# Sharing the expert adds differently between VectorE and TensorE, and the final squares on ScalarE

## The chip, the cores and the metric

The kernel runs on one core of one Trainium2 chip. The metric is the device time of one execution in microseconds (us), the median of several. TensorE is called PE in the profile, VectorE DVE, ScalarE ACT, GpSimd POOL and SyncE SP.

## What is computed

One step of a one-layer streaming encoder. The layer mixes tokens with an RWKV recurrence (8 heads of 64) and a window attention, projects the result back, and then sends each token through PEER experts: product keys pick 16 of 16,384 one-neuron experts for each of 8 heads, so each token has 128 experts.

```
x = x + concat(rwkv_out, attn_out) @ w_out
q = rms_norm(x) @ w_q -> s1, s2 against key1, key2
v1, i1 = top_k(s1, 16); v2, i2 = top_k(s2, 16)
best_s, pos = top_k(v1 + v2, 16)          # 16 experts per head
gate = softmax(best_s)
act  = gelu(einsum('thed,td->the', down[expert], t))
x = x + einsum('the,thed->td', gate * act, up[expert])
y = rms_norm(x, norm_final_g)
```

D is 1024, everything is fp32. There are 1024 prompt tokens and 8 x 16 sample tokens.

## The kernel before

The 1152 tokens are nine tiles of 128, tile 0 being the sample tokens. For a tile, each of its 128 expert slots is one indirect gather by GpSimd (L1628) of 128 rows of 8 KB (down and up side by side), 1 MB in all, into one of `RING` = 12 buffers. On a slot then work: VectorE with the dot (L1683), ScalarE with gelu (L1639) and the gate's scale (L1642), and last the add of the up row times its coefficient. The add exists in two kinds. A V add is one VectorE instruction (L1693) into `x2`. A P add is two matmuls (L1669, four records in the trace) with a diagonal matrix that ScalarE makes (L1649); it accumulates in two PSUM banks. When a tile's slots are through, `last` sums `x2` and the banks (L1702), squares, takes the root, and scales by the reciprocal and the gain. The gather of a slot waits until the add of the slot twelve before has freed the buffer.

The experts of tile t run beside the mixing and routing of tile t+1. Each engine's program is written out mark by mark: 71 marks in a tile's mixing and routing, marks 7 to 11 lora and factors, 12 to 16 the five iterations of the recurrent solve, 17 to 25 the state maps, 26 to 28 group norm, 29 to 38 attention, 39 to 42 `w_out`, 43 to 47 queries, 48 to 71 top-k. At each mark an engine first gives out its share of slots, `slots.upto(m)`. `STAGES` is the table that says how many: each row is (last mark, slots, share of V adds), and `stage_tables` turns the shares into a list of V slots by summing them up. Tile 0 has a table of its own, `FIRST`. A dot comes at its slot's mark, a V add one mark later (`ADD_LAG`), a P add two marks later (`PE_LAG`). The last slots of a tile run in the first seven marks of the next turn (`Turn`), where they stand as marks 72 to 77; at mark 7 `last` follows. The experts of the last tile run alone.

Of the kernel before, what the change touches and what calls it, by code (L numbers as in the profile page):

```python
# [10 lines left out]
ALU = mybir.AluOpType  # L11
ACT = mybir.ActivationFunctionType
AX = mybir.AxisListType

P = 128
D = 1024
# [35 lines left out]
DVE_LINKS = 30  # L52
DVE_LINKS_SAMPLE = 46
ROUTE_LINKS = 41
END_LINKS = 4

class Signal:
# [39 lines left out]
def prepare(nc, A, C, W, spare, p_sample, ps):  # L98

    with ExitStack() as ctx:
# [134 lines left out]
        def _(pe):  # L236
# [39 lines left out]

BEGIN, LAST, END = 6, 7, MARKS + 4
STAGES = ((6, 2, 0.2), (7, 4, 0.2),
          (16, 19, 0.7),
          (25, 14, 0.6),  # L280
          (28, 8, 0.3),
          (38, 21, 0.4),
          (42, 9, 0.7),
          (47, 16, 0.8),
          (51, 4, 0.3),
          (59, 8, 0.0),
          (67, 11, 0.0),
# [165 lines left out]
def mix_and_route(nc, A, C):  # L453
# [4 lines left out]
    with ExitStack() as ctx:  # L458
# [3 lines left out]
        def flag(name, per=1, first=None):  # L462
            return Signal(ctx, nc, name, per, first)
# [181 lines left out]
        sums_read = flag("sums_read")  # L645
        ssq2_ready = flag("ssq2_ready")
        std2_ready = flag("std2_ready")
        y_ready = flag("y_ready")
        y_stored = flag("y_stored", 16)
        gain_f_in = flag("gain_f_in", 16)  # L650
# [796 lines left out]
        with ExitStack() as own:  # L1447
# [69 lines left out]
            @block.gpsimd  # L1517
            def _(pool):
                for i in range(SPLITS):
                    g, u = divmod(i, PROMPT_TILES)  # L1520
                    at = g * PG
                    n = min(PG, P_RWKV - at)
                    moved, kept = split[:, i % 2, 0, 0:n], split[:, i % 2, 1, 0:n]
                    if u == 0:
                        if g:
                            pool.wait_ge(split_ready.sem, 2 * i)
                        pool.dma_start(mu_part[:, 0:n], row(A["mu"])[:, at:at + n].to_broadcast([P, n])).then_inc(mu_in.sem, 16)
                        pool.wait_ge(mu_in.sem, 16 * (g + 1))
                    pool.wait_ge(proj_copied.sem, i + 1)
                    if i >= 2:  # L1530
                        pool.wait_ge(split_stored[i % 2].sem, 32 * (i // 2))
                    pool.tensor_tensor(moved, pbuf[:, i % 3, 0:n], mu_part[:, 0:n], ALU.mult).then_inc(split_ready.sem, 1)  # L1532
                    pool.wait_ge(split_ready.sem, 2 * i + 1)
                    pool.tensor_tensor(kept, pbuf[:, i % 3, 0:n], moved, ALU.subtract).then_inc(split_ready.sem, 1)
                    pool.wait_ge(split_ready.sem, 2 * i + 2)
                    pool.dma_start(A["p_moved"][1 + u * P:1 + u * P + P, at:at + n], moved).then_inc(split_stored[i % 2].sem, 16)
                    pool.dma_start(A["p_kept"][u * P:u * P + P, at:at + n], kept).then_inc(split_stored[i % 2].sem, 16)
                for n in range(2):
                    pool.wait_ge(split_stored[n].sem, 32 * (SPLITS // 2))
# [53 lines left out]
        with ExitStack() as own:  # L1593
            def sb2(name, shape, dt=F32):
                return own.enter_context(nc.sbuf_tensor("ex_" + name, shape, dt))
# [7 lines left out]
            }  # L1603
            gain_f = part(pqk, D, (D,))
            coef = sb2("coef", [P, SLOTS])
            diag = sb2("diag", [P, DIAGS, P])
            kept = sb2("w_kept", [P, len(W_KEPT), D])
            rows = sb2("rows", [P, RING, 2 * D])
# [23 lines left out]
            def experts_scalar(act, t):  # L1632
                gate = gates[:, t % 2, :, :].rearrange("p h k -> p (h k)")

                def coefficients(slots):

                    for s in slots:
                        act.wait_ge(dotted.sem, dotted.due(t, s + 1))
                        act.activation(coef[:, s:s + 1], coef[:, s:s + 1], ACT.Gelu).then_inc(gelued.sem, 1)  # L1639
                    for s in slots:  # L1640
                        act.wait_ge(gelued.sem, gelued.due(t, s + 1))
                        act.activation(coef[:, s:s + 1], coef[:, s:s + 1], ACT.Copy, scale=gate[:, s:s + 1])\  # L1642
                           .then_inc(coefs.sem, 1)
                    for s in slots:
                        if s in on_pe(t):
                            n = on_pe(t).index(s)
                            act.wait_ge(coefs.sem, coefs.due(t, s + 1))
                            act.wait_ge(pe_used.sem, pe_used.due(t, n + 1))
                            act.activation(diag[:, diags.due(t, n) % DIAGS, :], ident[:, :], ACT.Copy, scale=coef[:, s:s + 1])\  # L1649
                               .then_inc(diags.sem, 1)  # L1650

                def last():
                    act.wait_ge(ssq2_ready.sem, ssq2_ready.due(t, 1))
                    act.activation(stat[:, 3:4], stat[:, 3:4], ACT.Sqrt).then_inc(std2_ready.sem, 1)

                return Experts(t, (coefficients, 0), last=last)

# [17 lines left out]
            def experts_vector(dve, t):  # L1675
                x2, tn = x2_of(t), tn_of(t)

                def dots(slots):
                    for s in slots:
                        g = t * SLOTS + s  # L1680
                        r = g % RING
                        dve.wait_ge(row_in[r].sem, 16 * (g // RING + 1))
                        dve.tensor_tensor_reduce(out=down[:, r, :], in0=down[:, r, :], in1=tn[:, :],  # L1683
                                                 scale=1.0, scalar=0.0, op0=ALU.mult, op1=ALU.add,
                                                 accum_out=coef[:, s:s + 1]).then_inc(dotted.sem, 1)

                def add(slots):
                    for s in slots:
                        if s in on_vector(t):
                            n, r = on_vector(t).index(s), (t * SLOTS + s) % RING  # L1690
                            dve.wait_ge(coefs.sem, coefs.due(t, s + 1))
                            dve.wait_ge(dve_used.sem, dve_used.due(t, n + VECTOR_CREDIT))
                            dve.scalar_tensor_tensor(out=x2[:, :], in0=up[:, r, :], scalar=coef[:, s:s + 1],  # L1693
                                                     in1=x2[:, :], op0=ALU.mult, op1=ALU.add)\
                               .then_inc(dve_used.sem, 1)

                def last():

                    link = Link(dve, end_link, t)
                    dve.wait_ge(dve_used.sem, dve_used.due(t, len(on_vector(t)) + VECTOR_CREDIT))  # L1700
                    dve.wait_ge(pe_used.sem, pe_used.due(t, len(on_pe(t)) + DIAGS))
                    link.hold(dve.tensor_tensor(x2[:, :], x2[:, :], banks(6, 2), ALU.add), sums_read)  # L1702
                    link(dve.tensor_tensor_reduce(out=tn[:, :], in0=x2[:, :], in1=x2[:, :], scale=1.0, scalar=0.0,
                                                  op0=ALU.mult, op1=ALU.add, accum_out=stat[:, 2:3]))
                    dve.tensor_scalar(stat[:, 3:4], stat[:, 2:3], 1.0 / D, RMS_EPS, ALU.mult, ALU.add)\
                       .then_inc(ssq2_ready.sem, 1)
                    dve.wait_ge(std2_ready.sem, std2_ready.due(t, 1))
                    link(dve.reciprocal(stat[:, 3:4], stat[:, 3:4]))
                    dve.wait_ge(gain_f_in.sem, 16 * (min(t, T - 1) + 1))
                    link(dve.scalar_tensor_tensor(out=x2[:, :], in0=x2[:, :], scalar=stat[:, 3:4], in1=gain_f,  # L1710
                                                  op0=ALU.mult, op1=ALU.mult))
                    dve.sem_inc(y_ready.sem, 1)
                    link.close()

                return Experts(t, (dots, 0), (add, ADD_LAG), last=last)
# [53 lines left out]

            @block.vector  # L1770
            def _(dve):
                dve.memset(S[:, :, :], 0.0)
                dve.sem_inc(dve_used.sem, VECTOR_CREDIT)
                dve.sem_inc(tile_end.sem, 1)
                ahead = None
                for t in range(T):
                    experts = experts_vector(dve, t)
                    slots = Turn(ahead, experts)
                    dve.wait_ge(tile_end.sem, tile_end.due(t + 1, 0))
                    mix_vector(dve, t + 1, m, slots)  # L1780
                    route_vector(dve, t + 1, slots)
                    dve.sem_inc(tile_end.sem, 1)
                    slots.upto(MARKS)
                    ahead = experts
                ahead.finish()
                experts_vector(dve, T).alone()
# [112 lines left out]
```

## Time and profile before

| what | value |
|---|---|
| median of 3 runs | 3831.85 us (3828.9 to 3833.67) |
| the profiled execution's own time, and its span | 3838.85 us, 3837.1 us |
| PE, DVE, ACT, POOL busy | 77%, 75%, 32%, 40% |
| bytes moved | 1409 MB, mean 367 GB/s |
| mean granted clock of PE | 0.871 of full |
| PE L1669, P adds | 1388.6 us |
| DVE L1683, dots | 1378.7 us |
| DVE L1693, V adds | 653.4 us |

### The profile page before, as it was taken

The numbers are of one execution on the slowest core, as the hardware profiler recorded it, in microseconds if no ns is written. First come the engines' busy times: TensorE is split into PE (matmuls) and PEld (weight loads), VectorE is DVE, ScalarE is ACT, GpSimd is POOL, SyncE is SP. The second block draws the span as 40 slices with busy tenths as digits, with TensorE's granted clock in tenths as the row PEclk, the third lists the DMA queues.
The fourth block names the chain that finished last, engine by engine and source line by source line (L and its number), as shares of the span: only waits on it lengthen the run. The fifth ranks groups of instructions, "written<-read, shape, count | busy, mean of one in ns | idle before, by whom it ended". The sixth has DMA issues, their size and how long they took to land.

```text
span 3837.1 us, 42718 instructions
## 1 busy us (share of the span) xinstructions
PE 2951.4 (77%) x13712; PEld 1731.3 (45%) x13712; DVE 2896.3 (75%) x5915; ACT 1221.1 (32%) x3831; POOL 1539.6 (40%) x1323
## 2 busy tenths in 40 slices
PE   7999978778767886787778876877787778776546
PEld 4655636444543554354526452635263536352112
DVE  2221548789969886988798879887978799789785
ACT  2212132424322432343233323332424243323223
POOL 1333124334433443344334433543334334435544
PEclk9999988898889888988888889978978889888769
DMA  8324469999999999999999999999999999999998
GB/s 269 104 94 160 144 244 410 417 425 369 399 425 408 377 383 425 408 380 408 425 403 371 396 425 390 376 426 422 381 366 412 420 374 397 426 425 382 427 427 373
DMA packets 239124, 1409.31 MB, mean 367 GB/s; under 512 B 27427, under 2 KB 52771, under 8 KB 91430
## 3 DMA queue, kind: packets, MB, share of 16 engines
q0 software_dynamic: 170784, 1223.91, 77.3%
q1 hardware_dynamic: 57046, 164.97, 11.2%
q10 hardware_dynamic: 11072, 17.70, 1.3%
q8 instruction: 110, 1.80, 0.2%
q14 instruction: 112, 0.92, 0.1%
HBM read 1373.56 MB, written 34.17 MB: 367 GB/s over the span
## 4 chain that ended last, share of the span: by engine, by line
DVE 31%; PE 23%; DMA 20%; issue 7%; ACT 3%; POOL 2%; DVEq 0%; POOLq 0%; PEldq 0%
DMA ex_rows<-experts,mx_expert 19%; DVE ex_rows L1683 12%; PE mx_ps L1669 9%; DVE mx_acc L1693 5%; POOL ex_rows L1628 2%; DMA mx_ex<-w_out 2%; PE mx_ps L1076 2%; PE mx_ps L1083 2%; PE mx_ps L1040 1%; PE mx_ps L1079 1%; DVE mx_pqb L1434 1%; DVE mx_fac L1435 1%; PE mx_ps L1312 1%; DVE mx_pqb L1432 1%; PE mx_ps L1186 1%
## 5 line engine op out<-in xcount | busy, mean ns | idle before, releaser
L1628 POOL DMA_INDIRECT ex_rows<-experts,mx_expert x1152 | 1408.1, 1222 | 1919.6 <-PE mx_ps L1669 996.9
L1669 PE MATMUL mx_ps<-ex_rows,ex_diag 128*128 128x512 f32 x2572 | 1388.6, 682 | 440.9 <-ACT ex_diag L1649 433.3
L1683 DVE CUSTOM_DVE_ANT_0 ex_rows<-ex_rows,mx_acc 128x1024 f32<-128x1024 f32 x1152 | 1378.7, 1223 | 363.2 <-DMA ex_rows<-experts,mx_expert 342.0
L1669 PEld LDWEIGHTS mx_ps<-ex_rows,ex_diag 128*128 128x128 f32 x2572 | 517.3, 216 | 1160.1 <-issue 1153.1
L1639 ACT ACTIVATE ex_coef<-ex_coef 128x1 f32<-128x1 f32 x1152 | 223.3, 201 | 1924.4 <-DVE ex_coef L1683 1922.8
L1693 DVE SCALAR_TENSOR_TENSOR mx_acc<-ex_rows,ex_coef,mx_acc 128x1024 f32<-128x1024 f32 x509 | 653.4, 1284 | 25.8 <-ACT ex_coef L1642 11.8
L1492 PE MATMUL mx_ps<-pj_w,pj_hT 128*128 128x432 f32 x768 | 293.9, 541 | 5.5 <-ACT mx_acc L1505 4.7
L1642 ACT ACTIVATE ex_coef<-ex_coef,mx_gate 128x1 f32<-128x1 f32 x1152 | 282.5, 284 | 10.8
L1649 ACT ACTIVATE ex_diag<-cn_ident,ex_coef 128x128 f32<-128x128 f32 x643 | 242.5, 394 | 10.3
L1492 PEld LDWEIGHTS mx_ps<-pj_w,pj_hT 128*128 128x128 f32 x768 | 147.3, 195 | 138.6 <-issue 135.9
L1532 POOL TENSOR_TENSOR st_split<-mx_acc 128x432 f32<-128x432 f32 (+1 forms) x40 | 40.5, 1013 | 260.4 <-ACT mx_acc L1505 222.6
L1337 PE MATMUL mx_ps<-mx_arT,mx_fac 128*128 128x128 f32 x736 | 115.4, 327 | 12.7 <-ACT mx_arT L1266 10.0
L1337 PEld LDWEIGHTS mx_ps<-mx_arT,mx_fac 128*128 128x128 f32 x736 | 111.2, 241 | 17.1 <-ACT mx_arT L1266 13.0
L1040 PE MATMUL mx_ps<-mx_arT,mx_bkT 64*128 64x256 f32 x288 | 73.9, 500 | 52.8 <-ACT mx_bkT L730 52.8
L878 DVE TENSOR_TENSOR mx_p_cur<-mx_p_cur,mx_ps 128x1024 f32<-128x1024 f32 x44 | 53.7, 1220 | 70.1 <-PE mx_ps L1083 70.1
L1328 PE MATMUL mx_ps<-cn_keysT,mx_pqk 128*128 128x128 f32 x288 | 46.8, 314 | 76.0 <-ACT mx_pqk L1271 73.6
L1683 DVE DVE_READ_ACCUMULATOR2_ANT ex_coef<- 128x1 f32 x1152 | 94.3, 82 | 0.0
L1040 PEld LDWEIGHTS mx_ps<-mx_arT,mx_bkT 64*128 64x128 f32 x288 | 56.6, 248 | 78.7 <-ACT mx_bkT L730 58.6
L1639 ACT ACT_TABLE_LOAD x66 | 84.7, 1283 | 12.2 <-DVE ex_coef L1683 10.3
L1505 ACT ACTIVATE mx_acc<-mx_ps,pj_rstd 128x432 f32<-128x432 f32 x48 | 29.7, 619 | 156.2 <-PE mx_ps L1492 153.0
L1328 PEld LDWEIGHTS mx_ps<-cn_keysT,mx_pqk 128*128 128x128 f32 x288 | 40.6, 218 | 85.1 <-ACT mx_pqk L1271 80.2
L1312 PE MATMUL mx_ps<-mx_ex,mx_arT 128*128 128x512 f32 x144 | 67.4, 600 | 10.8 <-DMA mx_ex<-w_out 10.8
(321 smaller groups left out, 3706.4 us busy)
## 6 DMA issues: line engine op xcount, KB each, us to landing
mx_fac<-w_q SPq DMA_DIRECT2D x46, 512.0 KB, 12.8
mx_ex<-w_out SPq DMA_DIRECT2D x36, 512.0 KB, 9.7
mx_ex<-w_q SPq DMA_DIRECT2D x36, 512.0 KB, 19.0
ex_rows<-experts,mx_expert POOLq DMA_INDIRECT x1152, 14.7
proj_rows<-mx_acc ACTq DMA_DIRECT2D x48, 216.0 KB, 1.9
mx_p_cur<-w_q SPq DMA_DIRECT2D x19, 512.0 KB, 15.1
mx_xs<-w_q SPq DMA_DIRECT2D x19, 512.0 KB, 17.0
mx_fac<-w_out SPq DMA_DIRECT2D x18, 512.0 KB, 15.2
```

The costliest lines, as they stand in the source:

```text
L1040: last = pe.matmul(ps[:, first + q // 2, (q % 2) * 256:(q % 2) * 256 + 256], left[half(o), q, :], arT[half(o), q, :], start=True, stop=True)
L1312: last = pe.matmul(bank(2 + n), aT[:, k, :], w[:, n * 512:(n + 1) * 512], start=k == 0, stop=k == KC - 1)
L1328: last = pe.matmul(ps[:, g, j * P:(j + 1) * P], s12[:, 4 * g + j, :], keysT[:, j % 2, :], start=True, stop=True)
L1337: last = pe.matmul(ps[:, 2 + g, j * P:(j + 1) * P], w[:, k, :], aT[:, k, :], start=k == 0, stop=k == KC - 1)
L1492: last = pe.matmul(ps[:, PROJECTION_BANK[i], 0:PG], W["hT"][:, u, k, :], W["w"][:, g % 2, k, :], start=k == 0, stop=k == KC - 1)
L1628: pool.indirect_dma_start(rows[:, g % RING, :], None, A["experts"], bass.IndirectOffsetOnAxis(expert[:, t % 2, s:s + 1], 0))\
L1639: act.activation(coef[:, s:s + 1], coef[:, s:s + 1], ACT.Gelu).then_inc(gelued.sem, 1)
L1642: act.activation(coef[:, s:s + 1], coef[:, s:s + 1], ACT.Copy, scale=gate[:, s:s + 1])\
L1649: act.activation(diag[:, diags.due(t, n) % DIAGS, :], ident[:, :], ACT.Copy, scale=coef[:, s:s + 1])\
L1669: last = pe.matmul(bank(6 + c), diag[:, diags.due(t, n) % DIAGS, :], up[:, r, c * 512:(c + 1) * 512], start=n == 0, stop=n == len(on_pe(t) ...
L1683: dve.tensor_tensor_reduce(out=down[:, r, :], in0=down[:, r, :], in1=tn[:, :], scale=1.0, scalar=0.0, op0=ALU.mult, op1=ALU.add, accum_out ...
L1693: dve.scalar_tensor_tensor(out=x2[:, :], in0=up[:, r, :], scalar=coef[:, s:s + 1], in1=x2[:, :], op0=ALU.mult, op1=ALU.add)\
```

## The change

Two things. The shares of V adds in `STAGES` change for five ranges of marks: less in marks 8 to 16 and 17 to 25, more in 29 to 38, 39 to 42 and 43 to 47. And the squares' sum at a tile's end, with the scale by 1/D and the epsilon, is done by ScalarE in place of VectorE.

```diff
-END_LINKS = 4
+END_LINKS = 3
 STAGES = ((6, 2, 0.2), (7, 4, 0.2),
-          (16, 19, 0.7),
-          (25, 14, 0.6),
+          (16, 19, 0.45),
+          (25, 14, 0.4),
           (28, 8, 0.3),
-          (38, 21, 0.4),
-          (42, 9, 0.7),
-          (47, 16, 0.8),
+          (38, 21, 0.7),
+          (42, 9, 0.9),
+          (47, 16, 0.9),
           (51, 4, 0.3),
...
+            eps = sb2("eps", [P, 1])
...
                 def last():
+                    act.wait_ge(sums_read.sem, sums_read.due(t, 1))
+                    act.activation(tn_of(t)[:, :], x2_of(t)[:, :], ACT.Square, accum_out=stat[:, 2:3])\
+                       .then_inc(ssq2_ready.sem, 1)
+                    if t == 0:
+                        act.wait_ge(eps_ready.sem, 1)
                     act.wait_ge(ssq2_ready.sem, ssq2_ready.due(t, 1))
-                    act.activation(stat[:, 3:4], stat[:, 3:4], ACT.Sqrt).then_inc(std2_ready.sem, 1)
+                    act.activation(stat[:, 3:4], stat[:, 2:3], ACT.Sqrt, bias=eps[:, :], scale=1.0 / D)\
+                       .then_inc(std2_ready.sem, 1)
...
                     link.hold(dve.tensor_tensor(x2[:, :], x2[:, :], banks(6, 2), ALU.add), sums_read)
-                    link(dve.tensor_tensor_reduce(out=tn[:, :], in0=x2[:, :], in1=x2[:, :], scale=1.0, scalar=0.0,
-                                                  op0=ALU.mult, op1=ALU.add, accum_out=stat[:, 2:3]))
-                    dve.tensor_scalar(stat[:, 3:4], stat[:, 2:3], 1.0 / D, RMS_EPS, ALU.mult, ALU.add)\
-                       .then_inc(ssq2_ready.sem, 1)
                     dve.wait_ge(std2_ready.sem, std2_ready.due(t, 1))
...
+                dve.memset(eps[:, :], RMS_EPS).then_inc(eps_ready.sem, 1)
```

By the table, tiles 1 to 8 have 58 V adds and 70 P adds where they had 57 and 71. Through mark 26 there are eight V adds fewer and eight P adds more; in marks 29 to 47 there are ten V adds more and nine P adds fewer. Mark 47 has three V adds where it had two, the V add at mark 70 goes and one at mark 72 comes. Slot 127 is a P slot now. Marks 9, 11, 12, 15, 16, 17, 20 and 23 have a P add more. Tile 0 keeps its table. Line numbers behind L648 are one higher in the changed kernel, the P add is L1677 there, gelu, scale and diagonal are L1641, L1644 and L1651, the squares L1656 and the root L1661.

Three places in the program's order. The first is TensorE at the end of one tile and in the products of the next (`L1024` is a sum by a constant, `L1033` transposes, `L1040` to `L1061` are products of the factors, `L1076` starts the solve). Before:

```order
L1024 MATMUL mx_ps<-cn_rc,mx_sa 128x8 x4
L1669 MATMUL mx_ps<-ex_rows,ex_diag 128x512 x12
L1033 MATMUL mx_ps<-cn_ident,mx_fac 128x128 x16
L1669 MATMUL mx_ps<-ex_rows,ex_diag 128x512 x4
L1040 MATMUL mx_ps<-mx_arT,mx_bkT 128x256 x8
L1669 MATMUL mx_ps<-ex_rows,ex_diag 128x512 x2
L1040 MATMUL mx_ps<-mx_arT,mx_bkT 128x256 x8
L1669 MATMUL mx_ps<-ex_rows,ex_diag 128x512 x2
L1054 MATMUL mx_ps<-mx_bkT,mx_arT 128x128 x8
L1669 MATMUL mx_ps<-ex_rows,ex_diag 128x512 x2
L1061 MATMUL mx_ps<-mx_xs,mx_pqk 128x64 x8
L1076 MATMUL mx_ps<-mx_pqb,mx_ex 128x128 x8
```

After:

```order
L1025 MATMUL mx_ps<-cn_rc,mx_sa 128x8 x4
L1677 MATMUL mx_ps<-ex_rows,ex_diag 128x512 x14
L1034 MATMUL mx_ps<-cn_ident,mx_fac 128x128 x16
L1677 MATMUL mx_ps<-ex_rows,ex_diag 128x512 x4
L1041 MATMUL mx_ps<-mx_arT,mx_bkT 128x256 x8
L1677 MATMUL mx_ps<-ex_rows,ex_diag 128x512 x4
L1041 MATMUL mx_ps<-mx_arT,mx_bkT 128x256 x8
L1677 MATMUL mx_ps<-ex_rows,ex_diag 128x512 x2
L1055 MATMUL mx_ps<-mx_bkT,mx_arT 128x128 x8
L1677 MATMUL mx_ps<-ex_rows,ex_diag 128x512 x4
L1062 MATMUL mx_ps<-mx_xs,mx_pqk 128x64 x8
L1677 MATMUL mx_ps<-ex_rows,ex_diag 128x512 x2
```

The batch that ends a tile has seven adds for six (two matmuls each), and three more adds stand between the products and the solve.

The second is TensorE at the end of the solve; `L1083` adds a power to the product, `L1091` is the first of the work behind the solve. Before:

```order
L1083 MATMUL mx_ps<-mx_p_cur,mx_fac 128x128 x8
L1076 MATMUL mx_ps<-mx_fac,mx_ex 128x128 x8
L1083 MATMUL mx_ps<-mx_p_cur,mx_fac 128x128 x8
L1669 MATMUL mx_ps<-ex_rows,ex_diag 128x512 x2
L1083 MATMUL mx_ps<-mx_p_cur,mx_fac 128x128 x8
L1091 MATMUL mx_ps<-mx_pqb,mx_p_cur 64x128 x8
```

After:

```order
L1084 MATMUL mx_ps<-mx_p_cur,mx_fac 128x128 x8
L1677 MATMUL mx_ps<-ex_rows,ex_diag 128x512 x2
L1077 MATMUL mx_ps<-mx_fac,mx_ex 128x128 x8
L1084 MATMUL mx_ps<-mx_p_cur,mx_fac 128x128 x8
L1677 MATMUL mx_ps<-ex_rows,ex_diag 128x512 x4
L1084 MATMUL mx_ps<-mx_p_cur,mx_fac 128x128 x8
L1677 MATMUL mx_ps<-ex_rows,ex_diag 128x512 x2
L1092 MATMUL mx_ps<-mx_pqb,mx_p_cur 64x128 x8
```

Three more P adds stand here, one of them between the last product and `L1092`, where there was none.

The third is ScalarE at a tile's end, with its table loads. Before:

```order
L1642 ACTIVATE ex_coef<-ex_coef,mx_gate 128x1 x2
L1649 ACTIVATE ex_diag<-cn_ident,ex_coef 128x128 x2
L1654 ACT_TABLE_LOAD
L1654 ACTIVATE mx_stat<-mx_stat 128x1
L1639 ACT_TABLE_LOAD
L1639 ACTIVATE ex_coef<-ex_coef 128x1 x4
```

After:

```order
L1644 ACTIVATE ex_coef<-ex_coef,mx_gate 128x1 x2
L1651 ACTIVATE ex_diag<-cn_ident,ex_coef 128x128 x2
L1656 ACTIVATE mx_acc,mx_stat<-mx_acc 128x1024
L1661 ACT_TABLE_LOAD
L1661 ACTIVATE mx_stat<-mx_stat,ex_eps 128x1
L1641 ACT_TABLE_LOAD
L1641 ACTIVATE ex_coef<-ex_coef 128x1 x4
```

The squares need no load of their own; the load for the root stands between the squares and the root.

## Rows read from the trace of the kernel before

**Rows 1.** Windows, one per tile: length, DVE busy in dots, PE clock, DMA share, GB/s.
```profile
905.90:1278.80 372.90, 153.44 (x256) 0.87 0.97 397
1278.80:1654.70 375.90, 153.29 (x257) 0.86 0.97 399
1654.70:2026.20 371.50, 153.26 (x256) 0.87 0.98 403
2026.20:2402.70 376.50, 153.43 (x256) 0.86 0.97 398
2402.70:2774.20 371.50, 153.35 (x256) 0.88 0.99 406
2774.20:3153.10 378.90, 153.50 (x257) 0.84 0.96 393
3153.10:3522.50 369.40, 153.36 (x257) 0.88 0.99 405
```

**Rows 2.** Windows: length, busy PE, PEld, DVE, ACT, POOL, PE clock, DMA share, GB/s.
```profile
1729.00:1765.40 36.40, 29.89 (x396) 20.07 (x396) 34.64 (x55) 9.97 (x39) 19.10 (x16) 0.99 0.95 386
2101.10:2143.50 42.40, 36.44 (x396) 24.38 (x396) 34.88 (x56) 10.08 (x39) 17.23 (x16) 0.84 0.87 354
2846.10:2894.70 48.60, 42.62 (x396) 29.15 (x396) 34.94 (x56) 10.09 (x39) 18.00 (x16) 0.72 0.83 319
2282.00:2376.00 94.00, 68.55 (x227) 33.55 (x225) 89.97 (x313) 29.44 (x96) 34.69 (x33) 0.95 1.01 415
```

**Rows 3.** Timeline of TensorE at the solve's end, three tiles (idle before in brackets).
```profile
1729.12 1.58 PE L1091 MATMUL mx_ps<-mx_pqb,mx_p_cur 128*64 128x128 f32 x16 [3.82 <-DVE mx_p_cur L878]
1734.25 1.94 PE L1669 MATMUL mx_ps<-ex_rows,ex_diag 128*128 128x512 f32 x4
...
2101.22 1.65 PE L1091 MATMUL mx_ps<-mx_pqb,mx_p_cur 128*64 128x128 f32 x16 [3.82 <-DVE mx_p_cur L878]
2109.68 3.51 PE L1669 MATMUL mx_ps<-ex_rows,ex_diag 128*128 128x512 f32 x4
...
2846.22 2.46 PE L1091 MATMUL mx_ps<-mx_pqb,mx_p_cur 128*64 128x128 f32 x16 [3.82 <-DVE mx_p_cur L878]
```

**Rows 4.** The list of waits: us in total, times, longest.
```profile
POOL ex_rows L1628 <- PE mx_ps L1669: 996.9, 346, 12.8
```

**Rows 5.** Timeline of VectorE at mark 47 of one tile.
```profile
2282.07 1.23 DVE L1683 CUSTOM_DVE_ANT_0 ex_rows<-ex_rows,mx_acc 128x1024 f32<-128x1024 f32 x1 [2.54 <-DMA ex_rows<-experts,mx_expert]
2290.63 2.69 DVE L1693 SCALAR_TENSOR_TENSOR mx_acc<-ex_rows,ex_coef,mx_acc 128x1024 f32<-128x1024 f32 x2
2293.24 0.87 DVE L1368 MAX8 mx_y<-mx_pqk 128x8 f32<-128x128 f32 x4
```

**Rows 6.** Timeline of VectorE at mark 70 of one tile.
```profile
1998.08 1.28 DVE L1693 SCALAR_TENSOR_TENSOR mx_acc<-ex_rows,ex_coef,mx_acc 128x1024 f32<-128x1024 f32 x1 [0.60 <-ACT ex_coef L1642]
```

**Rows 7.** Timeline of TensorE at a tile's end and in the first solve iteration.
```profile
2021.20 10.55 PE L1669 MATMUL mx_ps<-ex_rows,ex_diag 128*128 128x512 f32 x24
...
2067.30 2.70 PE L1076 MATMUL mx_ps<-mx_pqb,mx_ex 128*128 128x128 f32 x16 [2.80 <-ACT mx_p_cur L737]
```

**Rows 8.** Timeline of VectorE at the same tile's end.
```profile
2031.86 1.22 DVE L1702 TENSOR_TENSOR mx_acc<-mx_acc,mx_ps 128x1024 f32<-128x1024 f32 x1 [2.07 <-PE mx_ps L1669]
...
2034.96 0.16 DVE L1708 RECIPROCAL mx_stat<-mx_stat 128x1 f32<-128x1 f32 x1 [0.27 <-ACT mx_stat L1654]
```

**Rows 9.** Timeline of ScalarE, in the projections and at a lora step.
```profile
11.90 1.06 ACT L197 ACTIVATE pj_squares<-pj_x_in 128x1024 f32<-128x1024 f32 x1 [4.74 <-DMA pj_x_in<-x]
12.86 0.19 ACT L197 ACTIVATION_READ_ACCUMULATOR pj_squares<-pj_x_in 128x1 f32 x1
...
2006.89 1.28 ACT L717 ACT_TABLE_LOAD   x1
2008.18 0.21 ACT L717 ACTIVATE mx_small<-mx_small 128x8 f32<-128x8 f32 x1
```

**Rows 10.** Timeline of GpSimd behind the solve of the tile at 1729.
```profile
1737.50 1.45 POOL L1628 DMA_INDIRECT ex_rows<-experts,mx_expert  x1 [6.49 <-issue]
```

More of the change, by code:

```diff
@@ L647, in mix_and_route @@
         std2_ready = flag("std2_ready")
+        eps_ready = flag("eps_ready")
         y_ready = flag("y_ready")
```

## The prediction

> **What bounds the kernel now.** I read the windows first, then the timelines at the places where they differ, then the list of waits. The windows view cut from first dot to first dot shows seven steady tiles of 369 to 379 us, with the transfer engines at a share of 0.96 to 0.99 [rows 1]. So transfers are near their limit, and what is left per tile is the few per cent in which they have nothing to do. Where are these? In the stretch of the state maps, marks 17 to 25, and around the tile's end. The same work takes 36.4 us in one tile, 42.4 in the next and 48.6 in another [rows 2], and the rate falls from 386 to 354 and 319 GB/s. What differs is the granted clock, 0.99, 0.84 and 0.72. The reader is to see how a slow TensorE makes transfers idle: GpSimd may gather into a buffer only after the add of twelve slots before, and 996.9 us of its idle time end with an add on TensorE [rows 4]. An add there takes 1.94 us at the full clock and 3.51 at the lower of the two levels [rows 3].
>
> From mark 47 to the tile's end VectorE sets the pace of the gathers: in the fourth stretch of [rows 2] it is busy 89.97 of 94.00 us, and each dot or add that is late there frees its buffer late. The transfers still show a share of 1.01 in it, so the ring has some slack; the debt is paid at the next place where the ring runs empty, behind the solve. I therefore take a tile's period as the length of this chain, from mark 47 over the tile's end to the last stall behind the solve, and a transfer-bound rest of fixed length. What delays the chain counts in full; what delays VectorE between marks 29 and 46 costs nothing, because its dots wait there for rows to land (the 2.54 us ahead of the first dot of [rows 5]).
>
> **The change part by part.** Sums are made against the profiled execution's own time of 3838.85 us, which is 7.0 above the median of 3831.85.
>
> *A, mark 47.* It gets three adds on VectorE where it had two [rows 5], 1.28 us each [rows 6] less the overlap of starts: 2.69/2 is 1.34, so I take +1.2 a tile, in front of the first MAX8. The other nine extra adds of marks 29 to 46 lie in waits for rows: nothing. If that cover were gone, they would cost 1.28 each, 11.5 a tile.
>
> *B, mark 70.* The V add of slot 117 goes, with its 0.60 us of waiting and 1.28 [rows 6]; slot 118 becomes V two marks later, where the coefficient is there: −0.6.
>
> *C, the tile's tail.* TensorE's batch ahead of the sum over the banks goes from six adds to seven (the first place of the order shows x14 for x12). The six take 10.55 us, so one is 1.76; VectorE already waits 2.07 us for them [rows 7, 8]. Nothing hides it: +1.75.
>
> *D, squares on ScalarE.* Before, from the end of L1702 (2031.86 + 1.22 = 2033.08) to the reciprocal at 2034.96 it takes 1.88 us [rows 8]. The table load of the root was out of the way, because ScalarE had nothing to do. Now: hand-over 0.27, squares with their accumulator read 12.86 + 0.19 − 11.90 = 1.15, the table load 1.28 which is issued behind the squares, root 0.21, hand-over 0.04 [rows 8, 9]. That is 2.95, so +1.05 on the path. The two instructions taken from VectorE give nothing back, as it waits for the root either way; the ends are +1.05 as computed and −0.23 if the load were hidden under the squares.
>
> Here the Trainium skill speaks against the change. In [rows 9] the load at 2006.89 is followed at 2008.18 by its activation and 1.28 us is all that it takes. The page ScalarE: Activation LUTs, What ACT_TABLE_LOAD costs, says each switch costs about 1.38 us of drain beside the 1.28 us of loading. By the page the sum would be some 11 us higher over eight exposed ends, an estimate from that page; by the row it is not.
>
> *E, the recurrent part.* Eight adds go from VectorE to TensorE through mark 26, six of them by mark 17 (marks 9, 11, 12, 15, 16, 17). Six at 1.94 are 11.6 us. TensorE's idle 2.80 us ahead of L1076 and 3.82 ahead of L1091 [rows 3, 7] take up 6.6 of them. I walked the marks of the tile at 1729, adding 1.94 where TensorE is the later one and taking 1.28 off where VectorE is: after mark 11 the chain is +1.9; at mark 12 the add fills the gap and the dip of the clock behind it goes (L1076 took 2.70 there), +1.0; after 15, +1.4; at 16 TensorE is 3.2 late but VectorE, an add lighter, only 0.7; with the add of mark 17, L1092 starts 1.2 late. Behind it, however, GpSimd was held 6.49 us at slot 35 [rows 10] until the P add of slot 23. That slot is V now; held is slot 36, by the add of slot 24, and its row comes 1.4 earlier. Later stalls cost 0.5. Net −0.9 a tile. Ends: nothing on the path, −2.6 (two V adds); all that the gaps don't take, +5.0. I stay near the lower one since VectorE and TensorE hand over to each other in each step and the gaps are where the walk finds them.
>
> *F, the clock.* Against the tiles at 371.5 us, the others of the first six are longer by 1.4, 4.4, 0, 5.0, 0 and 7.4, together 18.2 us [rows 1]; the state maps alone show 42.4 − 36.4 and 48.6 − 36.4 [rows 2]. In each tile TensorE stands 3.82 us ahead of L1091. At 2101 and 2846 the clock is lower right behind it (the add takes 3.51), at 1729 it isn't [rows 3]. The added P add of mark 17 stands in just this gap (second place of the order) and leaves at most 1.9 us of it. I take it that the clock stays at the full level in all of them: −18.2. The ends are 0 and −18.2. The Trainium skill, TensorE: Matmul & The Clock Gate, HAM oscillation, says that idle gaps between groups of matmuls send the clock down; by that page too the gain would be there, and the same rule speaks for the rival R1 below, where adds leave gaps.
>
> Sum: A to D are 1.2 − 0.6 + 1.75 + 1.05 = 3.4 a tile; with E 2.5, six times is +15.0. The last turn has A, B and E (−0.3; its tail falls beside a full ring), tile 0's end +1.05. At the kernel's end slot 127 is a P slot: 1.94 and a diagonal where there was 1.28, about +1.3, and D +1.05: +2.4. Together +18.1, less 18.2 of F: −0.1. Own time 3838.8, so **3832 us** as a median.
>
> **The rivals.**
> *R1, the clock still falls* (0.25). Its level is set by other gaps as well, and nine P adds fewer in attention and queries leave TensorE idler. F is then 0: +18, **3850 us**, slower. For it: the gap alone doesn't decide, as 1729 shows. It decides against my forecast once more than some 8 of the 18.2 us are missing.
>
> *R2, the tile's end is hidden* (0.22). The transfers' share of 1.01 up to just before it [rows 2] means the ring may be full enough to take 2.8 us without a later gather. C and D then cost nothing in six tiles: −16.8, **3815 us**, faster. Against it: the tile periods follow a delay of the chain (clock) one for one, but that is a later one.
>
> *R3, nothing reaches the end* (0.08): transfers bind all through, the clock's dips fall elsewhere: **3832 us**, no change.
>
> *R4, the load waits for the squares to drain* (0.05). If the load starts as much as one load's length (1.28) after them at eight ends: +10, **3842 us**. Rows 9 speak against it. The page named above states such a drain.
>
> **How the numbers follow.** My forecast has 0.40, with E's and F's ends giving it ±9 us by itself. Within 0.2%, 7.7 us, is about what a measurement of this kernel can tell from no change: 3824 to 3839.5. Of the forecast's 0.40, 0.30 lies there, 0.06 below, 0.04 above. Faster: 0.22 + 0.06 = 0.28. Same: 0.30 + 0.08 = 0.38. Slower: 0.25 + 0.05 + 0.04 = 0.34. The range takes in R2 with a bit of E's lower end and R1 with a bit of E's upper: 3809 to 3859; outside are E's full +5.0 a tile and everything good at once.
>
> **What would show it.** A: three V adds before the first MAX8, which comes 1.2 later after the first of these dots. C: TensorE's row at the tile's end counts 28 and takes 12.3 us. D: from the end of the sum over the banks to the reciprocal 2.9 us, with a table load between squares and root. E: L1092 with at most 1.9 us idle before it, no 6.49 us hold at slot 35 but one at 36. F: seven periods equal within 2 us, clock 0.99 in the state maps, all near 374. The prediction is wrong if the periods still differ by 4 or more (R1), or if a tile end 2.8 us longer leaves the period at 371.5 (R2), or if TensorE is the later engine at each hand-over in the solve (E's upper end).

## The result, and the profile after

The changed kernel takes 3861.12 us (median of 5, 3850.82 to 3863.63) beside 3832.28 of the kernel before in the same runs. The ratio is 1.0070, interval 1.0054 to 1.0086: slower by 29 us, where I had forecast no change. The profiled execution has a span of 3857.8 us.

The windows of the seven steady tiles, cut as in [rows 1] (length, DVE busy in dots, PE's clock, DMA share, GB/s):

```profile
910.10:1282.30 372.20, 153.14 (x256) 0.84 0.97 396
1282.30:1657.10 374.80, 153.26 (x256) 0.84 0.98 401
1657.10:2031.70 374.60, 153.16 (x257) 0.86 0.97 398
2031.70:2408.80 377.10, 153.17 (x257) 0.85 0.97 398
2408.80:2786.20 377.40, 153.22 (x256) 0.83 0.97 397
2786.20:3162.40 376.20, 153.19 (x256) 0.86 0.98 400
3162.40:3540.70 378.30, 153.14 (x257) 0.86 0.98 401
```

They sum to 2630.6 us where [rows 1] sum to 2616.6, so 14.0 of the 20.7 us by which the two spans differ; 4 lie ahead of tile 1 and 3 in the last tile. The profiled execution of before took 6.6 us more than its median, the one of after 1.5 less than its own, hence the 29 of the medians. The periods still differ among themselves, from 372.2 to 378.3 us. Now the windows of the state maps, marks 17 to 25, which answer to [rows 2] (length, busy PE, PEld, DVE, ACT, POOL, clock, DMA share, GB/s), and below them marks 8 to 16 of one tile, and 100 us in attention and queries:

```profile
1732.30:1768.90 36.60, 34.11 (x406) 21.84 (x404) 32.56 (x53) 10.78 (x41) 20.11 (x17) 1.00 1.01 418
2110.60:2147.20 36.60, 34.09 (x406) 21.84 (x404) 32.55 (x54) 10.79 (x41) 19.65 (x17) 1.00 1.01 418
2865.00:2901.60 36.60, 34.11 (x406) 21.84 (x404) 32.54 (x53) 10.79 (x41) 19.59 (x17) 1.00 1.01 417
...
2050.40:2110.60 60.20, 56.58 (x304) 40.98 (x304) 44.67 (x59) 22.34 (x70) 23.63 (x20) 0.88 0.91 371
1450.00:1550.00 100.00, 69.86 (x338) 49.23 (x338) 77.39 (x105) 24.74 (x88) 37.46 (x31) 0.78 1.02 418
```

Marks 8 to 16 of the same tile before:

```profile
2041.30:2101.10 59.80, 48.57 (x280) 38.27 (x280) 52.13 (x66) 20.15 (x64) 25.81 (x20) 0.86 0.99 409
```

The state maps are at 36.6 us and clock 1.00: the clock's part of what I called F happened (that the periods would become equal did not). The last of the rows after the change is the news. The transfers have a share of 1.02 there and move 418 GB/s. The same window of the kernel before:

```profile
1450.00:1550.00 100.00, 73.99 (x369) 52.84 (x369) 72.89 (x108) 26.09 (x92) 35.10 (x31) 0.86 1.01 424
```

The share is as full, the rate 424. So it isn't that transfers wait for something: full transfer engines move 1.4% less. It holds in tile 0's turn too, where the table of slots is the same as before; a window of it, of before and of after:

```profile
590.00:625.00 35.00, 31.40 (x212) 27.09 (x213) 27.00 (x35) 12.13 (x32) 13.25 (x11) 0.90 1.01 424
```

```profile
590.00:625.00 35.00, 31.56 (x216) 26.99 (x216) 27.31 (x35) 12.11 (x35) 14.44 (x11) 0.90 1.02 418
```

These windows mix the gathers with loads of weights. In some 29 us of each trace with gathers alone (window 1188.6 to 1217.5 of before, 1193.7 to 1222.5 of after) the step is larger, 427 to 419 GB/s or 1.9%; the 426 to 427 that the expectations below speak of is this rate.

```profile
DMA packets 1691, 12.35 MB, mean 427 GB/s; under 512 B 184, under 2 KB 184, under 8 KB 184
```

```profile
DMA packets 1654, 12.06 MB, mean 419 GB/s; under 512 B 182, under 2 KB 182, under 8 KB 182
```

A rate that drops at a full share points at the transfers themselves rather than at the engines' order; e1 and e2 below test it.

What had changed in them? The gathers have the same source, size and count (1152 of 1 MB). What differs is where they write. The new tile `eps` was allocated between `coef` and the ring `rows`. The allocator gives each tile a multiple of 32 bytes of a partition, so the 4 bytes of `eps` moved the ring from address 130048 (508 x 256) to 130080. Two tiles between them moved too: `diag`, which no transfer writes, and `w_kept`, which is loaded once, in tile 0's turn. The engines that read the ring take as long as before: a dot 1221 ns beside 1223, a V add 1283 beside 1284.

The tile's end, which answers to [rows 7, 8]: first TensorE's batch, then VectorE, then ScalarE.

```profile
2027.66 12.26 PE L1677 MATMUL mx_ps<-ex_rows,ex_diag 128*128 128x512 f32 x28
```

```profile
2040.04 1.22 DVE L1710 TENSOR_TENSOR mx_acc<-mx_acc,mx_ps 128x1024 f32<-128x1024 f32 x1 [4.78 <-PE mx_ps L1677]
2044.14 0.16 DVE L1712 RECIPROCAL mx_stat<-mx_stat 128x1 f32<-128x1 f32 x1 [2.88 <-ACT mx_stat L1661]
```

```profile
2041.35 1.06 ACT L1656 ACTIVATE mx_acc<-mx_acc 128x1024 f32<-128x1024 f32 x1 [6.11 <-DVEq L87]
2042.31 0.19 ACT L1656 ACTIVATION_READ_ACCUMULATOR mx_acc<-mx_acc 128x1 f32 x1
2042.52 1.28 ACT L1661 ACT_TABLE_LOAD   x1
2043.81 0.30 ACT L1661 ACTIVATE mx_stat<-mx_stat,ex_eps 128x1 f32<-128x1 f32 x1
```

Seven adds take 12.26 us, VectorE waits 4.78 for them, and from the end of the sum (2041.26) to the reciprocal it takes 2.88 us, with the table load between the squares and the root. The end of the solve, which answers to [rows 3], on TensorE, and GpSimd beside it, which answers to [rows 10]:

```profile
2107.49 1.95 PE L1084 MATMUL mx_ps<-mx_p_cur,mx_fac 128*128 128x128 f32 x16
2109.28 1.88 PE L1677 MATMUL mx_ps<-ex_rows,ex_diag 128*128 128x512 f32 x4
2111.09 1.58 PE L1092 MATMUL mx_ps<-mx_pqb,mx_p_cur 128*64 128x128 f32 x16
...
2116.22 1.94 PE L1677 MATMUL mx_ps<-ex_rows,ex_diag 128*128 128x512 f32 x4
```

```profile
2106.75 1.82 POOL L1630 DMA_INDIRECT ex_rows<-experts,mx_expert  x1 [2.23 <-PE mx_ps L1677]
2111.97 1.82 POOL L1630 DMA_INDIRECT ex_rows<-experts,mx_expert  x1 [0.92 <-PE mx_ps L1677]
2114.99 0.93 POOL L1630 DMA_INDIRECT ex_rows<-experts,mx_expert  x1 [1.21 <-DVE mx_acc L1701]
2118.97 1.95 POOL L1630 DMA_INDIRECT ex_rows<-experts,mx_expert  x1 [3.04 <-PE mx_ps L1677]
```

No gap is left before L1092, the add behind it takes 1.94 at the full clock, and GpSimd's longest hold behind L1092 is 3.04 us, where it was 6.49 in the tile at 1729 and 10.89 in the one at 2101. One of 4.00 us stands ahead of it now, at 2101.46 in the solve. Mark 47 has its third V add (4.06 us for three) ahead of the first MAX8, as said of [rows 5]:

```profile
2297.36 4.06 DVE L1701 SCALAR_TENSOR_TENSOR mx_acc<-ex_rows,ex_coef,mx_acc 128x1024 f32<-128x1024 f32 x3
2301.34 1.64 DVE L1369 MAX8 mx_y<-mx_pqk 128x8 f32<-128x128 f32 x8
```

### The profile page after: what moved, and what is told of

The parts are those of the page before. It is cut to its first block, busy times and chain, and to the rows that moved or that the text cites. A ratio compares the mean times of both kernels' runs of the same rounds, so it can differ in the third digit from the quotient of the medians.

```text
span 3857.8 us, 42638 instructions
## 1 busy us (share of the span) xinstructions
PE 2951.5 (77%) x13680; PEld 1711.2 (44%) x13680; DVE 2893.5 (75%) x5897; ACT 1232.9 (32%) x3841; POOL 1545.4 (40%) x1323
## 4 chain that ended last, share of the span: by engine, by line
DVE 30%; PE 24%; DMA 22%; issue 6%; ACT 3%; POOL 1%; DVEq 0%; POOLq 0%; ACTq 0%; PEldq 0%
DMA ex_rows<-experts,mx_expert 22%; PE mx_ps L1677 11%; DVE ex_rows L1691 11%; DVE mx_acc L1701 5%; PE mx_ps L1084 2%; PE mx_ps L1041 2%; PE mx_ps L1077 1%; POOL ex_rows L1630 1%; PE mx_ps L1080 1%; DVE mx_pqb L1435 1%; DVE mx_fac L1436 1%; DVE mx_pqb L1433 1%; DVE mx_pqb L1375 1%; DVE mx_y L1373 1%; DVE mx_y L1383 1%
## 5 line engine op out<-in xcount | busy, mean ns | idle before, releaser
L1677 PE MATMUL mx_ps<-ex_rows,ex_diag 128*128 128x512 f32 x2540 | 1404.6, 697 | 436.4 <-ACT ex_diag L1651 432.7
L1691 DVE CUSTOM_DVE_ANT_0 ex_rows<-ex_rows,mx_acc 128x1024 f32<-128x1024 f32 x1152 | 1376.9, 1221 | 302.6 <-DMA ex_rows<-experts,mx_expert 278.7
L1677 PEld LDWEIGHTS mx_ps<-ex_rows,ex_diag 128*128 128x128 f32 x2540 | 524.4, 221 | 1160.8 <-issue 1152.8
L1641 ACT ACTIVATE ex_coef<-ex_coef 128x1 f32<-128x1 f32 x1152 | 222.8, 201 | 1884.2 <-DVE ex_coef L1691 1883.8
L1701 DVE SCALAR_TENSOR_TENSOR mx_acc<-ex_rows,ex_coef,mx_acc 128x1024 f32<-128x1024 f32 x517 | 663.2, 1283 | 24.6 <-ACT ex_coef L1644 8.5
L1644 ACT ACTIVATE ex_coef<-ex_coef,mx_gate 128x1 f32<-128x1 f32 x1152 | 282.4, 284 | 10.8
L1651 ACT ACTIVATE ex_diag<-cn_ident,ex_coef 128x128 f32<-128x128 f32 x635 | 238.2, 394 | 10.5
L879 DVE TENSOR_TENSOR mx_p_cur<-mx_p_cur,mx_ps 128x1024 f32<-128x1024 f32 x44 | 53.7, 1221 | 101.9 <-PE mx_ps L1084 101.9
L1338 PE MATMUL mx_ps<-mx_arT,mx_fac 128*128 128x128 f32 x736 | 100.3, 298 | 16.6 <-DMA mx_fac<-w_q 14.4
L1338 PEld LDWEIGHTS mx_ps<-mx_arT,mx_fac 128*128 128x128 f32 x736 | 97.8, 214 | 24.3 <-DMA mx_fac<-w_q 16.1
L1313 PE MATMUL mx_ps<-mx_ex,mx_arT 128*128 128x512 f32 x144 | 82.6, 715 | 27.9 <-ACT mx_arT L1261 17.1
L1641 ACT ACT_TABLE_LOAD x66 | 84.7, 1283 | 12.2 <-DVE ex_coef L1691 10.4
L1329 PEld LDWEIGHTS mx_ps<-cn_keysT,mx_pqk 128*128 128x128 f32 x288 | 43.3, 231 | 97.3 <-ACT mx_pqk L1272 92.6
## 6 DMA issues: line engine op xcount, KB each, us to landing
mx_xs<-w_q SPq DMA_DIRECT2D x19, 512.0 KB, 18.2
```

The source lines that it names most:

```text
L1313: last = pe.matmul(bank(2 + n), aT[:, k, :], w[:, n * 512:(n + 1) * 512], start=k == 0, stop=k == KC - 1)
L1329: last = pe.matmul(ps[:, g, j * P:(j + 1) * P], s12[:, 4 * g + j, :], keysT[:, j % 2, :], start=True, stop=True)
L1338: last = pe.matmul(ps[:, 2 + g, j * P:(j + 1) * P], w[:, k, :], aT[:, k, :], start=k == 0, stop=k == KC - 1)
L1677: last = pe.matmul(bank(6 + c), diag[:, diags.due(t, n) % DIAGS, :], up[:, r, c * 512:(c + 1) * 512], start=n == 0, stop=n == len(on_pe(t) ...
```

## The experiments

Twelve kernels ran, in three sets, each set beside runs of the kernel before on the same chip (medians of these 3835.84, 3834.49 and 3834.92 us). The ratios are to those, with a 95% interval in brackets, and differences in us are worked out from them.

### First set: is it the address?

**e1_eps_behind.** The changed kernel with `eps` allocated last.

```diff
             coef = sb2("coef", [P, SLOTS])
-            eps = sb2("eps", [P, 1])
             diag = sb2("diag", [P, DIAGS, P])
             kept = sb2("w_kept", [P, len(W_KEPT), D])
             rows = sb2("rows", [P, RING, 2 * D])
+            eps = sb2("eps", [P, 1])
```

> The changed kernel in full, but the one-column tile eps is allocated behind the ring rows instead of ahead of it, so that rows starts at address 130048 of a partition (a multiple of 512) as before, and not at 130080. Nothing else differs. Theory 1 (the 32 bytes by which eps moved the ring slow every gather down): the saturated rate is back at 426 to 427 GB/s from 418, and the time comes to 3832 or less, since the rest of my sum said no change. Theory 2 (the added P adds or the lower clock in attention and queries slow the transfers, or the chain is longer than I made it): the rate stays at 418 and the time at 3861.

Measured: 3832.79 us, ratio 0.9992 (0.9980 to 1.0004). One line moved, and 0.78% is gone (1.0070 less 0.9992). The rate at a full share, in the same window as above:

```profile
1450.00:1550.00 100.00, 66.17 (x347) 48.20 (x348) 79.31 (x120) 25.82 (x89) 38.08 (x31) 0.84 1.01 425
```

Its periods vary as those of before do, though the clock is 1.00 in the state maps of all seven tiles (length, DVE busy in dots, PE clock, DMA share, GB/s; the other three are 374.5, 371.5 and 378.9 us):

```profile
907.70:1277.00 369.30, 153.02 (x257) 0.87 0.97 400
1277.00:1652.80 375.80, 153.03 (x257) 0.85 0.97 401
1652.80:2025.20 372.40, 153.02 (x256) 0.86 0.97 403
2025.20:2394.90 369.70, 153.09 (x257) 0.87 0.98 404
```

**e2_before_pad.** The kernel before, with nothing but an unused tile.

```diff
             coef = sb2("coef", [P, SLOTS])
+            sb2("pad", [P, 1])
             diag = sb2("diag", [P, DIAGS, P])
```

> The kernel before with an unused tile of one column allocated where eps stands in the changed kernel; no instruction differs. Theory 1: the saturated rate falls from 427 to 418 GB/s and the time goes up by as much as the changed kernel's, 20 to 35 us, so 3852 to 3867. Theory 2: 427 GB/s and 3832, as no work has changed.

Measured: 3863.61 us, ratio 1.0076 (1.0055 to 1.0098). No instruction differs from the kernel before, and it is as slow as the changed one. The window:

```profile
1450.00:1550.00 100.00, 74.46 (x370) 51.88 (x368) 73.24 (x110) 26.80 (x93) 35.97 (x30) 0.87 1.02 418
```

It is 418 GB/s at a share of 1.02. Theory 2 falls with these two: neither the added P adds nor the lower clock in attention slow the transfers. e1 has both and moves 425 at a clock of 0.84 here and 424 at 0.79 in the window 1830:1930; e2 has neither and moves 418 at 0.87.

**e3_shares_only** and **e4_squares_only** take the change apart, both with the ring at 130048.

```diff
-          (16, 19, 0.7),
-          (25, 14, 0.6),
+          (16, 19, 0.45),
+          (25, 14, 0.4),
           (28, 8, 0.3),
-          (38, 21, 0.4),
-          (42, 9, 0.7),
-          (47, 16, 0.8),
+          (38, 21, 0.7),
+          (42, 9, 0.9),
+          (47, 16, 0.9),
```

> The kernel before with the new shares of STAGES alone: squares and root as before, no eps tile, ring at 130048. By my sum without term D (1.05 at each tile's end): 3832 - 8 = 3824, with the state maps at 36.6 us in each tile. If the shares themselves cost the 29 us (theory 2), 3855 or more.

Measured: 3822.87 us, ratio 0.9964 (0.9952 to 0.9976), −14 us where −8 was expected; the interval, −18 to −9, leaves −8 just out.

e4 keeps the shares of before and takes the other half of the change (shown are its main lines; root and epsilon are as in the change):

```diff
+                    act.wait_ge(sums_read.sem, sums_read.due(t, 1))
+                    act.activation(tn_of(t)[:, :], x2_of(t)[:, :], ACT.Square, accum_out=stat[:, 2:3])\
...
-                    link(dve.tensor_tensor_reduce(out=tn[:, :], in0=x2[:, :], in1=x2[:, :], scale=1.0, scalar=0.0,
-                                                  op0=ALU.mult, op1=ALU.add, accum_out=stat[:, 2:3]))
```

> Squares and root on ScalarE alone, with the shares of before and eps behind the ring (ring at 130048). By term D, +1.05 at seven tile ends and one at the kernel's end: 3832 + 8 = 3840. If ScalarE's part at the tile end is what costs (a rival), 3850 or more; if it is hidden, 3832.

Measured: 3846.9 us, ratio 1.0031 (1.0016 to 1.0046), +12 us where +8 was expected, and 8 lies in the interval (6 to 18). The two parts add up to −2 us (−0.36% and +0.31%), e1 is at −3, and the sum of the prediction was 0. That it is this near is in part luck: the two parts were 6 us too good and 4 us too bad.

### Second set: which alignment?

Three kernels are the kernel before with a larger unused tile in e2's place, of 64, 128 and 256 bytes: rows at 130112, 130176 and 130304. The first, e5_off64 (e6_off128 has 32 for the 16, e7_off256 64):

```diff
             coef = sb2("coef", [P, SLOTS])
+            sb2("pad", [P, 16])
```

> The kernel before with an unused tile of 64 bytes ahead of the ring: rows starts at 130112, a multiple of 64 and not of 256. If a start at a multiple of 64 is enough, the saturated rate is 426 to 427 GB/s and the time that of before; if it must be 256, the rate is 418 and the time some 28 us longer.

> The same with 128 bytes: rows at 130176, a multiple of 128 and not of 256. If 128 is enough 427 GB/s, else 418 and some 28 us longer.

> The same with 256 bytes: rows at 130304, a multiple of 256 and not of 512. By each theory of alignment up to 256 the rate is 427 and the time that of before, 3832 to 3836. If any move of the ring costs (its place among banks, not its alignment), it is 418 and longer.

Measured: e5_off64 3857.48 us, ratio 1.0058 (1.0035 to 1.0082); e6_off128 3854.1 us, 1.0061 (1.0037 to 1.0085); e7_off256 3829.39 us, 0.9985 (0.9966 to 1.0004). The windows of the three:

```profile
1450.00:1550.00 100.00, 73.17 (x355) 51.84 (x355) 71.24 (x101) 26.57 (x94) 34.60 (x30) 0.86 1.02 418
```

```profile
1450.00:1550.00 100.00, 75.36 (x362) 53.11 (x361) 71.79 (x105) 25.86 (x91) 35.88 (x31) 0.84 1.02 419
```

```profile
1450.00:1550.00 100.00, 73.56 (x371) 52.10 (x370) 73.64 (x108) 26.15 (x92) 36.18 (x30) 0.87 1.01 425
```

418, 419 and 425 GB/s, with 3, 3 and 8 runs. So starts 32, 64 and 128 bytes past a multiple of 256 all cost the same rate, and a start at a multiple of 256 that isn't one of 512 costs nothing (a multiple of 256 is what counts, of the offsets tried).

The Trainium skill, DMA: Bandwidth & Descriptors, How a descriptor splits into AXI transactions, says that a transfer's descriptor is cut at 256-byte boundaries, and one that starts off them needs a further transaction. The trace agrees in where the step lies. The page gives the case for reads; the runs show it for the address written in SBUF. In size they don't agree. On a row of 8 KB one more transaction is 3.1% more of them, and by the page's count in beats of 32 bytes the row would take 0.4%, 0.8% and 1.6% more at the three offsets; both are estimates from that page. The rows show 1.4% to 1.5% at a mix with weight loads and 1.9% for gathers alone at 32 bytes, and no growth with the offset. Why the step has this size stays open.

**e8_all_aligned** puts the buffers of `w_q` and `w_out` at multiples of 256 too, on e3's shares (in all kernels above they stand 64 to 224 bytes past one); the ring goes to 130560, 510 x 256.

```diff
+        sb("pad0", [P, 16])
         p_cur = sb("p_cur", [P, HEADS * P + RW])
...
+        sb("pad1", [P, 32])
         loraT = sb("loraT", [P, 3 * P])
...
+        sb("pad2", [P, 24])
         fac = sb("fac", [P, 4, RW])
...
+            sb2("pad3", [P, 56])
             coef = sb2("coef", [P, SLOTS])
```

> The shares of e3_shares_only, with unused tiles that put the four other buffers into which weights are loaded (mx_p_cur, mx_xs, mx_ex, mx_fac) at multiples of 256, and the ring as well. They take about 165 MB of the 1409. At the 2% that the ring showed, 165 MB at 427 GB/s are 386 us of traffic and so 8 us, of which about half falls where transfers bind: -4 against e3, 3819 beside 3823. If these loads don't care, 3823.

Measured: 3818.11 us, ratio 0.9960 (0.9947 to 0.9972) beside e3's 0.9964. The interval holds both expectations, so whether these loads care stays open.

### Third set: the terms of the sum

**e9_recurrent_only** and **e10_attention_only** split the shares.

```diff
-          (16, 19, 0.7),
-          (25, 14, 0.6),
+          (16, 19, 0.45),
+          (25, 14, 0.4),
```

> The kernel before with the new shares of marks 8 to 25 alone (0.45 and 0.4); attention, queries and tail as before, 49 V adds, ring at 130048. This is terms E and F of my sum: -0.9 in seven tiles and -18.2, together -24 us, a ratio of 0.9937. If the relief is only what e3 showed, 0.996; if the P adds cost more than the clock gives back, 1 or more.

Measured: 3805.45 us, ratio 0.9914 (0.9894 to 0.9934): −33 us where −24 was expected (the interval is −41 to −25, so the forecast was too small). It is seen in the steady tiles: the seven periods of its trace sum to 2586.7 us, 29.9 less than before.

```diff
-          (38, 21, 0.4),
-          (42, 9, 0.7),
-          (47, 16, 0.8),
+          (38, 21, 0.7),
+          (42, 9, 0.9),
+          (47, 16, 0.9),
```

> The kernel before with the new shares of marks 29 to 47 alone (0.7, 0.9, 0.9), so 66 V adds, and with them the changed slots at marks 47, 70 and 72 and seven P adds in the tail; ring at 130048. These are terms A, B and C: 2.35 in six tiles, 0.6 in the seventh, 1.3 at the end, +16 us, a ratio of 1.0042. If these adds are hidden and the clock does it all, 1.0; if lower clock in attention and queries costs beside them, 1.006 or more.

Measured: 3846.35 us, ratio 1.0028 (1.0014 to 1.0043): +11 us (5 to 16) where +16 was expected, the upper end of the interval. e9 and e10 together make −22 us where e3, which has both, makes −14; within their intervals that can be the same, so whether the halves add up isn't shown. The windows of the state maps in three tiles, first of e9, then of e10:

```profile
2092.80:2129.40 36.60, 34.09 (x406) 21.84 (x404) 32.56 (x54) 10.78 (x41) 19.65 (x17) 1.00 1.01 417
2461.10:2497.70 36.60, 34.06 (x406) 21.84 (x404) 32.55 (x54) 10.78 (x41) 19.56 (x17) 1.00 1.01 417
2830.00:2866.60 36.60, 34.10 (x406) 21.84 (x404) 32.55 (x53) 10.78 (x41) 19.62 (x17) 1.00 1.00 419
```

```profile
1727.30:1770.60 43.30, 37.15 (x396) 25.78 (x396) 34.89 (x56) 9.96 (x39) 18.44 (x16) 0.82 0.84 343
2104.00:2143.20 39.20, 32.98 (x396) 22.58 (x396) 34.86 (x55) 9.96 (x39) 19.09 (x16) 0.91 0.92 366
2853.90:2896.30 42.40, 36.44 (x396) 24.42 (x396) 34.91 (x55) 10.09 (x39) 18.13 (x16) 0.84 0.88 354
```

With the P adds in the recurrent part the clock is 1.00 and the stretch 36.6 us each time; without them it is 0.82 to 0.91 and 39.2 to 43.3. So the new shares of marks 8 to 25, and nothing in attention, keep the clock up here; attention's fewer P adds don't pull it down, since after has both. That the add that fills the 3.82 us ahead of L1091 does it, and not the others of marks 8 to 25, is likely but not shown: no run has that one alone.

**e11_early_root_table.** e1, and a root of one column ahead of the wait for the sum.

```diff
                 def last():
+                    if t == 0:
+                        act.wait_ge(eps_ready.sem, 1)
+                    act.activation(eps[:, 1:2], eps[:, 0:1], ACT.Sqrt)
                     act.wait_ge(sums_read.sem, sums_read.due(t, 1))
```

> e1 (the changed kernel with eps behind the ring) with one more root of one column on ScalarE ahead of the squares, whose result nobody reads: it draws the table load forward into the wait for the sum over the banks, and the squares need no load. Term D then becomes 0.27 + 1.15 + 0.28 = 1.7 us against 1.88 before, where e1 has 2.95: -1.25 at eight ends, -10 us against e1, so a ratio of 0.9966 beside e1's 0.9992. If the load was hidden under the squares already, e1's ratio.

Measured: 3818.74 us, ratio 0.9955 (0.9939 to 0.9972), −14 us beside e1 where −10 was expected (by the two intervals −22 to −6). ScalarE and VectorE at a tile's end:

```profile
2022.21 1.06 ACT L1659 ACTIVATE mx_acc<-mx_acc 128x1024 f32<-128x1024 f32 x1 [4.41 <-DVEq L87]
2023.17 0.19 ACT L1659 ACTIVATION_READ_ACCUMULATOR mx_acc<-mx_acc 128x1 f32 x1
2023.39 0.29 ACT L1662 ACTIVATE mx_stat<-mx_stat,ex_eps 128x1 f32<-128x1 f32 x1
```

```profile
2020.90 1.22 DVE L1711 TENSOR_TENSOR mx_acc<-mx_acc,mx_ps 128x1024 f32<-128x1024 f32 x1 [4.60 <-PE mx_ps L1678]
2023.72 0.16 DVE L1713 RECIPROCAL mx_stat<-mx_stat 128x1 f32<-128x1 f32 x1 [1.60 <-ACT mx_stat L1662]
```

From the end of the sum (2022.12) to the reciprocal it is now 1.60 us, with 1.88 before and 2.88 in the changed kernel. So with the load out of the way this path is 0.28 us shorter than before; in time, 0.9955 beside e3's 0.9964 is within their intervals, so a gain from squares on ScalarE isn't shown.

**e12_best.** e9's shares, e11's early root, e8's addresses.

> What the runs point to: the shares of e9, the early root of e11, all buffers of transfers at multiples of 256. e9's ratio by its forecast 0.9937, the early root another -1.5 us in all: 0.993, about 3808. If e9 gives only 0.996, 0.9955.

Measured: 3799.93 us (3797.4 to 3802.61), ratio 0.9901 (0.9881 to 0.9921), the fastest of all: 35 us under the kernel before, and some 61 under the changed one by the medians of different sets. 0.993 was expected, just outside the interval, and nearly all of the gain is e9's: its 0.9914 lies within e12's interval, so what the early root and the addresses of the weights add isn't shown. The windows of three of its steady tiles:

```profile
2377.90:2746.60 368.70, 0.89 0.98 407
2746.60:3115.10 368.50, 0.88 0.98 404
3115.10:3483.50 368.40, 0.89 0.99 408
```

The periods hardly vary: all seven lie between 367.4 and 368.7 us, where e9 has 367.1 to 371.9. (In the window 1450:1550 e9 and e12 move 421 GB/s although their rings lie at multiples of 256: a short dip falls into it there, to 344 and 333 GB/s in single slices of 2.5 us. From 1430 to 1530 both move 425.)

## Why the prediction was wrong

The step that failed is the "transfer-bound rest of fixed length", to which the prediction added the chain's delays. Its sum has terms for the adds and the squares that move, and none for the new tile: `eps` isn't named anywhere, and that a tile of 4 bytes moves every tile allocated behind it was put at nothing without a reason. The rest wasn't of fixed length, because the rate at a full share fell from 424 to 418 GB/s. e2 shows the missing term by itself, +0.76%, some 29 us, with no instruction changed; the changed kernel has +0.70%, and with the ring back at its place (e1) it takes 3832.79 us, −3 beside its own runs of before (−8 to +2).

The forecast of the rest, 0, agrees with e1's −3, but that is in part luck. E and F were forecast at −24 and measured −33 (e9), A to C +16 and +11 (e10), D +8 and +12 (e4). Measured alone they add up to −10, so either they don't simply add or the difference lies within their intervals; the runs don't tell which. And what the prediction said of F, that the periods would become equal, didn't come about.

Point by point, for the rest:

- *That transfers are near their limit in each tile* was right. That 1.4% in rate shows as 0.76% in time would mean that a full share sets the pace in about half of the kernel's length, an estimate from these two numbers; the first 530 us, at a mean share of 0.43, are not of it.
- *A and the hidden V adds.* Three adds stand ahead of the MAX8. In attention and queries VectorE is at 77.39 of 100 us, and that the other nine cost nothing is borne out by e10: without their cover they were put at 11.5 us a tile, and A to C with the kernel's end measured +11 (5 to 16) in all, for +16. B has no row of its own.
- *C.* Forecast 12.3 us for the batch, measured 12.26. VectorE's wait went from 2.07 to 4.78, more than 1.75, since VectorE comes earlier to it: 7.60 us after the batch begins, where it was 8.59.
- *D.* Forecast 2.95 us from the sum to the reciprocal, measured 2.88. In time 8 forecast, 12 measured (6 to 18), and e11 gave 14 back by taking the load away (forecast 10). That D costs time at all goes against R2, by which the tile's end is hidden. The drain behind each table switch, R4, isn't to be seen: the load starts at 2042.52, 0.02 us after the accumulator's read ends, and the root 0.01 after the load.
- *E.* L1092 has no idle time ahead of it, where I had allowed up to 1.9 us. The stall at slot 35 is gone, as said. What I hadn't followed is that the stalls move forward: marks 8 to 16 move 371 GB/s where they moved 409, as TensorE is busy 56.58 of 60.20 us there (48.57 of 59.80 before), and the state maps behind them 418 where they moved 354. What E is worth by itself no run shows.
- *F.* That the new shares of the recurrent part keep the clock up in the state maps is shown by e9 against e10. The size isn't right and its working failed. I took 18.2 us from the tile periods, as what the longer tiles have above 371.5. But e1, with clock 1.00 in all its state maps, still has tiles of 369.3 to 378.9 us. Part of the difference now lies ahead of the state maps: from the first dot to L1092 the tile of 375.8 us takes 79.3 us, with TensorE busy 70.4 at a clock of 0.89, and the tile of 369.7 takes 75.8, with 66.9 busy at 0.91. In the state maps themselves a tile with a lowered clock was longer by 6.0 and 12.2 us [rows 2], and e9's −33 us leaves, with E at its forecast of −6, some 27 for F. That is worked out from other runs, not measured by itself.
- *R1*, which would also give some 3850, is half there. Its sign, periods that differ by 4 us or more, did show (6.1 in the changed kernel, 9.6 in e1), and the clock is lower elsewhere, in attention and queries; but in the state maps it stayed up, and e1 gives the whole 29 us back with the clock at 0.79 in attention (window 1830:1930) as well. So it isn't the cause. Without the windows of the state maps and e1 one would have taken it for that.
- *R3*, that nothing reaches the end, falls with e9's −33 us.

## What to carry to other kernels

A new tile, however small, moves what is allocated behind it. Look at the start addresses of the buffers that take most of the traffic, or allocate small tiles last; here a ring that started off a multiple of 256 cost 0.6% to 0.8% of the kernel. And when a rate falls at a full DMA share, look at addresses and sizes of the transfers before the order of the work.

A table load of 1.28 us cost nothing here where ScalarE was idle ahead of it. Work put on ScalarE between that idle time and the function that needs the table laid the load bare (2.88 us for 1.88), and one dummy instruction of the same function took it forward again (1.60).

## What the hardware showed that I had not expected

In the window from 1450 to 1550 us, at a full share and mostly gathers of 8 KB rows into SBUF, the rate was 424 to 425 GB/s in before, e1 and e7, with the ring at a multiple of 256 bytes of a partition, and 418 to 419 with 32, 64 or 128 bytes more; with gathers alone it was 427 and 419. The granted clock of TensorE was 0.72 to 0.99 in the state maps behind a stand of 3.82 us, and 1.00 in all seven tiles with the new shares, where P adds fill it, although the clock in attention and queries went from 0.86 to 0.78.
